# Dilated attention on eight cores: sums and denominators kept in PSUM by residue of 16

**Profile.** The page is one execution under the profiler, slowest core; times in us unless marked ns, Lnnn a source line. Parts: engine busy times, 40 slices in busy tenths (PEclk is TensorE's granted clock), DMA queues, the critical chain, the costliest instruction groups (busy, mean ns, idle before and its releaser), DMA issues.

```text
span 3588.4 us, 58538 instructions; the slowest of 8 cores (3577.7 to 3588.4 us)
## 1 busy us (share of the span) xinstructions
PE 3515.5 (98%) x22708; PEld 2145.4 (60%) x22708; DVE 1384.2 (39%) x2534; ACT 681.1 (19%) x1274; POOL 291.0 (8%) x559
## 2 busy tenths in 40 slices
PE   6999999999999999999999999998999999999999
PEld 3666666666667444444444465665566666666666
DVE  3434333333332334333323323655644343333333
ACT  3211000000365000101000145553430000000000
POOL 0100000000000111021111000000000001000000
PEclk9999999999999999999999999999999999999999
DMA  6745535353654666478675567453454435353435
GB/s 149 124 80 95 107 56 95 59 92 56 130 120 95 116 122 103 85 120 134 117 126 90 99 172 176 109 131 70 113 110 74 81 62 93 63 87 68 80 60 131
DMA packets 139835, 363.25 MB, mean 101 GB/s; under 512 B 38032, under 2 KB 66064, under 8 KB 116528
## 3 DMA queue, kind: packets, MB, share of 16 engines
q0 software_dynamic: 78912, 278.96, 45.6%
q1 hardware_dynamic: 60656, 80.55, 7.2%
HBM read 604.93 MB, written 33.46 MB: 178 GB/s over the span
## 4 chain that ended last, share of the span: by engine, by line
PE 93%; DMA 3%; DVE 1%; issue 1%; ACT 1%; SPq 0%; DVEq 0%; ACTq 0%; POOL 0%; POOLq 0%
PE ps L618 51%; PE ps L644 25%; PE ps L1842 3%; PE ps L1389 3%; PE ps L1348 2%; PE ps L937 2%; PE ps L906 2%; PE ps L521 1%; DMA arena<-xpT 1%; PE ps L1682 1%; DMA arena<-ctile 1%; DMA arena<-w1d 1%; PE ps L1368 1%; DMA arena<-w1gu 0%; PE ps L1698 0%
## 5 line engine op out<-in xcount | busy, mean ns | idle before, releaser
L618 PE MATMUL ps<-arena 128*128 128x347 bf16 (+2 forms) x11264 | 1867.7, 329 | 8.9 <-DMA arena<-w1gu 6.7
L618 PEld LDWEIGHTS ps<-arena 128*128 128x128 bf16 x11264 | 1101.6, 98 | 760.5 <-issue 13.4
L644 PE MATMUL ps<-arena 128*128 128x347 bf16 (+2 forms) x5632 | 950.7, 329 | 4.3 <-DMA arena<-w1d 3.0
L644 PEld LDWEIGHTS ps<-arena 128*128 128x128 bf16 x5632 | 549.7, 98 | 379.5 <-issue 10.0
L718 DVE SCALAR_TENSOR_TENSOR arena<-ps,arena 128x347 f32<-128x347 f32 (+2 forms) x768 | 431.7, 562 | 533.0 <-PE ps L644 532.9
L668 ACT ACTIVATE arena<-arena 128x347 f32<-128x347 f32 (+2 forms) x352 | 185.4, 527 | 2269.7 <-DVE arena L703 2269.5
L703 DVE TENSOR_TENSOR arena<-ps,arena 128x347 f32<-128x347 f32 (+2 forms) x352 | 197.9, 562 | 723.3 <-PE ps L618 717.7
L708 DVE TENSOR_TENSOR arena<-arena,ps 128x347 bf16<-128x347 f32 (+2 forms) x352 | 197.1, 560 | 289.1 <-PE ps L618 286.3
L705 DVE TENSOR_TENSOR arena<-arena 128x347 f32<-128x347 f32 (+2 forms) x352 | 198.4, 564 | 272.8 <-ACT arena L668 272.8
L535 ACT ACTIVATE arena<-arena 128x347 bf16<-128x347 f32 (+5 forms) x339 | 171.8, 522 | 188.6 <-DVE arena L1568 72.9
L521 PE MATMUL ps<-arena 128*128 128x347 bf16 (+3 forms) x339 | 110.5, 344 | 36.6 <-ACT arena L535 34.1
(11 more groups left out here) (180 smaller groups left out, 1389.6 us busy)
## 6 DMA issues: line engine op xcount, KB each, us to landing
arena<-w1gu POOLq DMA_DIRECT2D x88, 1024.0 KB, 8.9
arena<-w2gu POOLq DMA_DIRECT2D x44, 1024.0 KB, 8.0
arena<-win POOLq DMA_DIRECT2D x36, 1024.0 KB, 9.0
arena<-w1d POOLq DMA_DIRECT2D x128, 256.0 KB, 5.3
arena<-ctile POOLq DMA_DIRECT2D x80, 256.0 KB, 6.4
arena<-w2d POOLq DMA_DIRECT2D x64, 256.0 KB, 4.9
arena<-w1d POOLq DMA_DIRECT2D x64, 192.0 KB, 4.7
hscr<-arena SPq DMA_DIRECT2D x16, 520.0 KB, 4.7
```

The lines of the kernel that those rows point to most:

```text
L618: m = e.matmul(ps[:, :n], lhsT=self.WP[q % 4][:, k * NCH + ko, :], rhs=XN[:, ko, t0:t0 + n], start=(ko == 0), stop=(ko == NCH - 1))
L644: m = e.matmul(ps[:, :n], lhsT=WD[d % 4][:, k, :], rhs=ACTB[:, k, t0:t0 + n], start=(k == 0), stop=(k == gn - 1))
```

**Starting point.**

| | before |
|---|---|
| two timed runs | 3593.65 and 4204.9 us (median 3899.27) |
| profiled execution, its own time | 3589.95 us |
| its span (slowest core) | 3588.4 us |
| spans of the 8 cores | 3577.7 to 3588.4 us |
| TensorE (PE) busy | 3515.5 us, 98% |
| DVE busy | 1384.2 us, 39% |
| ACT busy | 681.1 us, 19% |
| granted TensorE clock, mean of a core | 0.992 to 0.995 |
| chain that ended last | PE 93%, DMA 3%, the rest 4% |

**Computes.**

```python
DILATED = ((128, 1), (512, 4), (2048, 16))   # (window, dilation), 8 heads of 128
...
logits = jnp.einsum('brnihd,brnjhd->brnhij', qr, kb) * SCALE + bias
logits = jnp.where(valid[:, None], logits, -jnp.inf)
m = jnp.max(logits, axis=-1)
p = jnp.exp(logits - m[..., None])
s = jnp.sum(p, axis=-1)
o = jnp.einsum('brnhij,brnjhd->brnihd', p, vb)
...
num = sum(jnp.exp(m - mx)[..., None] * o for o, m, _ in stats)
den = sum(jnp.exp(m - mx) * s for _, m, s in stats)
return num / den[..., None]
```

**Modification.** Banks 4 to 7 hold column r * 32 + a for token 16 * a + r of the half: each residue of 16 has 32 neighbouring columns. Items of dilation 16 now write 32 neighbouring columns for a residue, those of dilation 4 four runs of 32, and those of dilation 1 (128 tokens in a block) 16 runs of 8. So that TensorE reads its moving operand in memory order, ACT's exponential writes the probabilities of dilation 1 and 4 in an order grouped by residue; and DVE's product of a half reads PSUM in order and writes `CAT` in steps of 16 tokens.

```diff
--- before.py
+++ after.py
@@ -106,6 +106,14 @@
                 out.append((i * 256 + j * 128, 128, ct * 512 + r, 4, half * 512 + r, 4))
         return out
     return [(i * 64, 64, (t - 4) * 8 + i, 16, (t - 4) * 8 + i, 16) for i in range(8)]
+
+
+def sums_of(ps, dil, i, n):
+
+
+    if dil == 1:
+        return ps.rearrange("p (r b a) -> p b r a", r=16, b=4)[:, i:i + n]
+    return ps.rearrange("p (b r a) -> p r b a", b=4, r=4)[:, i:i + n]
 
 
 class Kernel:
@@ -1692,20 +1700,24 @@
                 e.wait_ge(self.pt_set, b + 1)
                 if it not in (4, 5):
                     O, Dn = self.PS[4 + half], self.PS[6 + half]
+                    dil = 1 if it in (0, 1, 6, 7) else 4
+                    split = "p (n r a) -> p n r a" if dil == 1 else "p (n b a) -> p n b a"
+                    size = dict(r=16, a=8) if dil == 1 else dict(b=4, a=32)
                     for c, n, k0, ks, q0, qs in item_parts(it):
                         v = self.V1[i][:, k0 // 128 - 7, :] if ks == 1 else self.V4[i][:, k0 // 512 - 1, k0 % 4, :]
-                        o = q0 - half * 512
-                        m = e.matmul(O[:, o:o + (n - 1) * qs + 1:qs], lhsT=v, rhs=pt[:, c:c + n], start=False, stop=False, skip_group_check=True)
+                        q = (q0 - half * 512) // 128 if dil == 1 else q0 % 4
+                        m = e.matmul(sums_of(O, dil, q, n // 128), lhsT=v, rhs=pt[:, c:c + n].rearrange(split, **size), start=False, stop=False,
+                                     skip_group_check=True)
                     m.then_inc(self.pt_used, 1)
                     self.n_pt += 1
-                    q0 = item_parts(it)[0][4] - half * 512
+                    q0 = item_parts(it)[0][4]
+                    q = (q0 - half * 512) // 128 if dil == 1 else q0 % 4
                     for j in range(2):
-                        if it in (0, 1, 6, 7):
-                            out, src = Dn[:, q0:q0 + 256], pt[:, j * 256:(j + 1) * 256]
+                        if dil == 1:
+                            src = pt[:, j * 256:(j + 1) * 256].rearrange(split, **size)
                         else:
-                            out = Dn.rearrange("p (c r) -> p r c", r=4)[:, q0:q0 + 2, :]
-                            src = pt.rearrange("p (r x c) -> p r x c", r=2, x=2)[:, :, j, :]
-                        m = e.matmul(out, lhsT=self.ones[1], rhs=src, start=False, stop=False, skip_group_check=True)
+                            src = pt.rearrange("p (n x b a) -> p x n b a", n=2, x=2, b=4)[:, j]
+                        m = e.matmul(sums_of(Dn, dil, q, 2), lhsT=self.ones[1], rhs=src, start=False, stop=False, skip_group_check=True)
                     if it == 9:
                         self.complete(m, ("od", h, 1))
                         self.pt_free[b] = (self.psum_full, self.banks.n)
@@ -1718,9 +1730,9 @@
                     for hf in range(2):
                         O, Dn = self.PS[4 + hf], self.PS[6 + hf]
                         for r in range(8):
-                            e.matmul(O[:, r0 + r:512:16], lhsT=self.V16[i][:, r0 + r, :], rhs=pt[:, r * 64 + hf * 32:r * 64 + hf * 32 + 32],
+                            e.matmul(O[:, (r0 + r) * 32:(r0 + r) * 32 + 32], lhsT=self.V16[i][:, r0 + r, :], rhs=pt[:, r * 64 + hf * 32:r * 64 + hf * 32 + 32],
                                      start=False, stop=False, skip_group_check=True)
-                        m = e.matmul(Dn.rearrange("p (c r) -> p r c", r=16)[:, r0:r0 + 8, :], lhsT=self.ones[1],
+                        m = e.matmul(Dn[:, r0 * 32:(r0 + 8) * 32].rearrange("p (r c) -> p r c", r=8), lhsT=self.ones[1],
                                      rhs=pt.rearrange("p (r c) -> p r c", r=8)[:, :, hf * 32:hf * 32 + 32], start=False, stop=False, skip_group_check=True)
                         if hf == 0 and it == 5:
                             self.complete(m, ("od", h, 0))
@@ -1760,7 +1772,9 @@
 
     def half_dve(self, e, h, half):
         e.wait_ge(self.den_set, 2 * h + half + 1)
-        e.tensor_tensor(out=self.CAT[:, h, half * 512:half * 512 + 512], in0=self.PS[4 + half][:, :], in1=self.rden[half], op=ALU.mult).then_inc(self.half_set, 1)
+        e.tensor_tensor(out=self.CAT[:, h, half * 512:half * 512 + 512].rearrange("p (a r) -> p r a", r=16),
+                        in0=self.PS[4 + half].rearrange("p (r a) -> p r a", r=16), in1=self.rden[half].rearrange("p (r a) -> p r a", r=16),
+                        op=ALU.mult).then_inc(self.half_set, 1)
         if h < 7:
             e.wait_ge(self.half_set, 2 * h + half + 1)
             e.memset(self.PS[4 + half][:, :], 0.0)
@@ -1773,7 +1787,11 @@
                 if t >= 4:
                     used, count = self.pt_free[t - 4]
                     e.wait_ge(used, count)
-                e.activation(out=self.Pt[t % 4], in_=self.tmp[t % 2], func=AF.Exp).then_inc(self.pt_set, 1)
+                pt, tm, it = self.Pt[t % 4], self.tmp[t % 2], t % 10
+                if it not in (4, 5):
+                    r = 16 if it in (0, 1, 6, 7) else 4
+                    pt, tm = pt.rearrange("p (n r a) -> p n a r", n=4, r=r), tm.rearrange("p (n a r) -> p n a r", n=4, r=r)
+                e.activation(out=pt, in_=tm, func=AF.Exp).then_inc(self.pt_set, 1)
             for half, lag in ((0, 9), (1, 13)):
                 if t >= lag and (t - lag) % 10 == 0 and (t - lag) // 10 < 8:
                     self.half_act(e, (t - lag) // 10, half)
```

**Effect.** Run time went up by 2.2%.

| | before | after |
|---|---|---|
| profiled execution, its own time | 3589.95 us | 3675.43 us |
| span of its slowest core | 3588.4 us | 3673.9 us |
| spans of the 8 cores | 3577.7 to 3588.4 us | 3662.9 to 3673.9 us |
| TensorE busy | 3515.5 us | 3525.3 us |
| ACT busy | 681.1 us | 789.2 us |

Both kernels also had executions hundreds of microseconds longer in which cores of a die ran at a lower clock; they are left out, and the undisturbed ones give a ratio of 1.0215 (95% interval 1.0175 to 1.0256). The change made the kernel slower, by about 85 us; whether that is over 2%, the interval leaves open.

The account below looks back on a forecast made before the run. It took TensorE to bound the attention stage: 18.7 us saved, less 2 for narrow products, 2 for the later stretch and 1 for waits, about 14 us, from 3590 to 3576 us; 8 times in 10 between 3566 and 3592 us.

Parts of the forecast that it names:

- What bounds the stage: Attention steps between input projections: TensorE bounds them, busy 49.37 of 50 us, DVE 30.77 and ACT 28.92.
- What the new columns save on TensorE: Score sums and denominators in PSUM: 48 items of dilation 4 and 16 save 0.39 us each, 18.7 us.
- the narrow products: Dilation 16 items on TensorE: eight narrow products each need their own weights, so 2 us of gain taken off.
- Runs of 8 columns: Dilation 1 items writing PSUM: expected to stay near 0.46 us; in the adverse case they give back 12.5 us.
- What of it reaches the time: Whole kernel: 18.7 - 2 - 2 - 1, about 14 us gained, from 3590 to 3576 us, 0.4%.
- the later stretch: From 2400 us, TensorE busy 42.23 of 50 us at clock 0.93: half of its quarter counted, 2 us off.
- 1 us for waits: ACT's permuted exponentials and DVE's 16 permuted outputs: charged 1 us of waits in all.
- The price of the permuted writes: ACT's exponentials and DVE's 16 outputs: their slack covers the permuted writes except for 1 us of waits.
- some 20 us of slack in 50: ACT and DVE in the attention stage: said to have that slack for the permuted exponentials and outputs.
- its strongest adverse case: Runs of 8 give back 12.5 us, doubled exponentials hold TensorE 15 us or more: 3604 us; no chance of its own.

**Why the prediction was wrong.**

The prediction was 3576 us, 14 us under the kernel before; the kernel got 85 us slower. Below, an item is one of the ten attention steps of a head, and the stage is the stretch from the first product of the query and key projection to the first product of the output projection, which holds 85.0 of the 85.5 us between the two spans.

**What bounds the stage: right before, not after.** It took TensorE as the bound of the attention stage, and so the trace of before has it (49.37 of 50 us busy). With the change TensorE is idle for 99 of 437 us, and the chain of work that ended last goes through ACT and DVE: the exponential has 14.2% of it and DVE's output 7.5%, where neither was among the listed lines before, and TensorE's projection fell from 25.4% to 11.2%.

**What the new columns save on TensorE: right.** It expected 18.7 us less 2 for the narrow products. With the new columns alone (the exponential and the output in order again) an item of dilation 4 went from 0.85 to 0.44 us, one of dilation 16 from 0.85 to 0.64 us, which makes 16.5 us, and TensorE's busy time in the stage fell by 15.6 us. Runs of 8 columns cost nothing: dilation 1 stayed at 0.46 us. A page of the Trainium skill (Advanced Engine Details and Errata, Memory Cachelines) says that PSUM is fastest where every two consecutive elements are contiguous, and these rows agree.

**What of it reaches the time: too high by about half.** It took 2 us off for the later stretch and 1 us for waits, and forecast 14. With the new columns alone the stage was 6.0 us shorter, and the kernel 0.23% faster (interval 0.04 to 0.42%). TensorE's busy time fell by 15.6 us, but its idle time grew by 9.5 us, about 8 of them in three waits for ACT and DVE.

**The price of the permuted writes: the step that failed.** The prediction charged 1 us for them, because ACT and DVE had some 20 us of slack in 50. It had no duration of a scattered write and took none into its sum; even its strongest adverse case only doubled the exponential. The trace after has 2.48 us for an exponential that took 0.63, and 2.30 us for an output that took 0.69. On ACT that is 80 exponentials in 162.0 us instead of 48.8, of which the 64 of dilation 1 and 4 are permuted: 113 us more work in a stage of 352 us in which ACT was already busy for 185. The two sum to 299 us (ACT was busy for 293 in the changed kernel), and the slack is gone wherever two or three exponentials stand in a row. Three in a row in the changed kernel:

```profile
2324.68 7.11 ACT L1794 ACTIVATE arena<-arena 128x512 bf16<-128x512 f32 x3
```

For DVE's output the slack misled in another way: the output stands between the end of one half and the first product of the next, where TensorE comes to wait behind it, however idle DVE is on average.

**The main cause is ACT's permuted writes of the probabilities; DVE's permuted outputs are the smaller one.** Put on the new columns one at a time, ACT's lengthened the stage from 346.0 to 417.1 us (+71.1 us; kernel 1.89% slower than before), and DVE's to 376.8 us (+30.8 us; kernel 0.63% slower). With both it is 437.0 us, and with neither the kernel is 0.23% faster than before. The 16 outputs, 26 us longer in all, added 19.8 us of idle time to TensorE and 11.0 us of busy time at a lower clock.

**The clock adds to it.** Of the 91.0 us between the new columns alone and the changed kernel, 64 us are idle time of TensorE (34.6 to 98.6 us) and 27 us are longer busy time (311.4 to 338.4 us) for the same products: the granted clock of the stage fell from 0.96 to 0.88, between its levels of 1.2 and 2.4 GHz, after TensorE had begun to stand idle. In the changed kernel an item of dilation 16 takes 0.64 us in one place and 0.86 us soon after 3.67 us without work, and 16 products of 512 columns take 4.62 instead of 3.62 us.

**Scattered access is the reason, not permuting as such.** With the same permutations walked on the reading side, and writes in order, an exponential takes 1.07 us and an output 1.03 us, and the kernel is 0.34% slower than before instead of 2.15%. The permuted side walks in as many nested loops in both kernels, so their number is not what parts them. The Trainium skill (Advanced Engine Details and Errata, Memory Cachelines) says that SBUF has 16-byte lines and that an access which goes to another line each time pays. The runs agree with it, in both directions: every element of the permuted writes (2 bytes, steps of 16 to 64 bytes) and of the permuted reads (4 bytes, steps of 16 to 128 bytes) goes to another line than the one before. DVE's read walks PSUM and SBUF alike, so its 1.03 us cannot be put down to one of them. That the write is dearer than the read, 2.48 against 1.07 us for 512 columns, is measured here. Whether that is for its size of 2 bytes or for being a write was not tried.

**What could have been read before.** The kernel before has such a walk in its own trace: the scores of dilation 16 read queries of 2 bytes in steps of 32 bytes, and their keys (the weights) too. Timeline of TensorE before:

```profile
2308.55 3.62 PE L1389 MATMUL ps<-arena 128*128 128x512 bf16 x16
...
2312.22 1.15 PE L1682 MATMUL ps<-arena 128*128 128x64 bf16 x8
2313.19 0.62 PE L1698 MATMUL ps<-arena 128*128 128x128 bf16 x4
```

These 8 x 64 columns take 0.97 us (2312.22 to 2313.19), where 16 products of 512 neighbouring columns each took 3.62 us, 0.23 us each. A factor of four stood there for 2-byte elements of SBUF in steps of 32 bytes; how much of it is the queries and how much the keys, the rows do not part. With it, an exponential of dilation 1 or 4 would have been put at some 2.5 us instead of 0.63, which makes 64 x 1.9 = 120 us more, or some 24 us in each 50 of the 253 us over which the exponentials are spread. That is more than the 20 us of slack. It is an estimate from those rows that lends TensorE's factor to ACT.

**What to carry to other kernels.**

A layout that spares TensorE a scattered access moves it to another engine if the data still have to be permuted; price the permutation there, per element, from a row that has the same element size and step, before counting on "slack". Where a permutation must be made, the side that reads was the cheaper one here. Slack that is read as busy share over 50 us says nothing of an instruction that stands in line between two groups of products: there most of its length counts (19.8 us of idle TensorE for 26.2 us of longer outputs here), and the clock fell on top (0.92 instead of 0.96).

**What the runs showed of the hardware that was not expected.**

- 512 columns of 2 bytes written to SBUF take 2.48 us on ACT in steps of 16 or 64 bytes (0.63 in order) and 2.30 us on DVE in steps of 32 bytes (0.69 in order): about four and three times. The same permutations on the 4-byte reading side (steps of 16 or 64 bytes on ACT, 128 on DVE) take 1.07 and 1.03 us.
- TensorE writes PSUM in runs of 8 and of 32 columns at the same pace as in one run: items of 1024 columns take 0.46 and 0.44 us, against 0.85 us with every fourth or every sixteenth column.
- An instruction behind a scattered write on ACT shows a longer time as well. The logarithm that follows it (128x512 from PSUM) had a median of 0.91 us, and 0.58 us in the kernel before and with the permutations on the reading side, though its own operands did not change. In a handover of the changed kernel its record begins at 2335.35 us, 0.51 us before that of the exponential ends at 2335.86; in the kernel before such an overlap was 0.09 us. That covers the longer time there, so the record is not to be read as a price of its own:

```profile
L1805 ACT ACTIVATE arena<-ps x16: 597/906/942, 2277.6 to 2596.7; 128x512 f32<-128x512 f32 x16
```
